# mLSTM gates with one chunk of one head per partition, and the running maximum taken from chunk maxima and a scan over chunk ends

## The edit

The gates are still made in one block ahead of the chunk loop, but each tile now holds one chunk of one head per partition: 64 partitions by 128 tokens. The bias is added first, on VectorE, in the layout of the load, for which it is broadcast to 128 partitions. Two transposes give the rows. The cumulative sum and the running maximum are scans over 128 tokens in each of the 64 partitions. The last elements of both are turned into one row on one partition, where four scans of 16 steps, one for each head, give A at the end of every chunk; two small rows are turned back into a column, and one maximum with it gives A. A is turned to token-major and then, with 16 transposes, to the 4x2048 rows that the chunk loop reads. Five more TensorE instructions turn the four results and broadcast the weight of the old state, whose tile has its two inner axes exchanged. The exponentials of ScalarE take the chunk's constant as their bias.

```diff
-        wold=sb("wold", [128, NH, NC])
+        wold=sb("wold", [128, NC, NH])
...
+            R=NC*NH
...
             def _(sp):
                 with nc.allow_non_contiguous_dma(reason="short rows of gates"):
                     sp.dma_start(zg[:], zt[:, :, Z_MI:Z_MI+8]).then_inc(loaded, 16)
-                    sp.dma_start(bias[:, 0:1], i_b.rearrange("l h -> h l")).then_inc(loaded, 16)
-                    sp.dma_start(bias[:, 1:2], f_b.rearrange("l h -> h l")).then_inc(loaded, 16)
+                sp.dma_start(bias[:, 0:NH], i_b.to_broadcast([128, NH])).then_inc(loaded, 16)
+                sp.dma_start(bias[:, NH:2*NH], f_b.to_broadcast([128, NH])).then_inc(loaded, 16)
...
             @block.tensor
             def _(pe):
-                pe.wait_ge(loaded, 64)
-                pe.wait_ge(made, 10)
+                pe.wait_ge(made, 6)
+                pe.wait_ge(biased, 2)
+                nc.tensor.transpose(ps[0:R, 0, 0:C], flat(gf[:]), ident[:]).then_inc(turned, 1)
+                nc.tensor.transpose(ps[0:R, 1, 0:C], flat(gi[:]), ident[:]).then_inc(turned, 1)
+                pe.wait_ge(v, 4)
+                nc.tensor.transpose(ps[0:1, 2, 0:R], b[:, C-1:C], ident[0:R, 0:R])
+                nc.tensor.transpose(ps[0:1, 2, R:2*R], top[:, C-1:C], ident[0:R, 0:R]).then_inc(ends_turned, 1)
+                pe.wait_ge(rows_ready, 2)
+                for q in range(2): t=nc.tensor.transpose(ps[0:R, 3, q:q+1], flat(mp[:, q]), ident[0:1, 0:1])
+                t.then_inc(cols_turned, 1)
+                pe.wait_ge(A_made, 1)
+                nc.tensor.transpose(ps[:, 4, 0:R], Ac[:], ident[0:R, 0:R]).then_inc(A_turned, 1)
+                pe.wait_ge(AT_ready, 1)
+
                 for c in range(NC):
-                    nc.tensor.transpose(ps[0:NH, c//4, (c%4)*128:(c%4)*128+128], zg[:, c, 0:4], ident[:])
-                    t=nc.tensor.transpose(ps[0:NH, 4+c//4, (c%4)*128:(c%4)*128+128], zg[:, c, 4:8], ident[:])
-                t.then_inc(turned, 1)
+                    t=nc.tensor.transpose(ps[0:NH, c//4, (c%4)*128:(c%4)*128+128], AT[:, c*NH:(c+1)*NH], ident[:])
+                t.then_inc(A_rows, 1)
                 pe.wait_ge(exp_done, 4)
-                for q, r in enumerate((a, win, en, ws)):
-                    for c in range(NC):
-                        nc.tensor.transpose(ps[:, 0, (q*NC+c)*NH:(q*NC+c+1)*NH], r[:, c*C:(c+1)*C], ident[0:NH, 0:NH])
-                for h in range(NH):
-                    t=nc.tensor.matmul(ps[:, 1, h*NC:(h+1)*NC], sel[:, h], Wo[:], start=True, stop=True)
-                t.then_inc(cols_ps, 1)
+                for q, r in enumerate((a, win, en, ws)): nc.tensor.transpose(ps[:, 5, q*R:(q+1)*R], r[:],
+                        ident[0:R, 0:R])
+                nc.tensor.matmul(ps[:, 6, 0:R], unit[:], flat(Wo[:]), start=True, stop=True).then_inc(cols_ps, 1)
             @block.scalar
             def _(act):
                 nc.scalar.preload_act_table_set(LN_EXP)
-                act.wait_ge(loaded, 64)
-                act.wait_ge(turned, 1)
-                nc.scalar.activation(I[:], ps[0:NH, 0:4].rearrange("h b n -> h (b n)"), ACT.Identity,
-                        bias=bias[:, 0:1]).then_inc(biased, 1)
-                nc.scalar.activation(Fg[:], ps[0:NH, 4:8].rearrange("h b n -> h (b n)"), ACT.Identity,
-                        bias=bias[:, 1:2]).then_inc(biased, 1)
-                act.wait_ge(biased, 2)
-                nc.scalar.activation(E[:], Fg[:], ACT.Abs).then_inc(absd, 1)
-                act.wait_ge(absd, 1)
-                nc.scalar.activation(E[:], E[:], ACT.Exp, scale=-1.0).then_inc(ln1p, 1)
-                act.wait_ge(ln1p, 1)
-                nc.scalar.activation(L[:], E[:], ACT.Ln, bias=1.0).then_inc(ln1p, 1)
-                act.wait_ge(v, 9)
-                nc.scalar.activation(win[:], win[:], ACT.Exp).then_inc(exp_done, 1)
-                act.wait_ge(v, 10)
-                nc.scalar.activation(en[:], en[:], ACT.Exp, scale=-1.0).then_inc(exp_done, 1)
-                act.wait_ge(v, 11)
-                nc.scalar.activation(ws[:], ws[:], ACT.Exp).then_inc(exp_done, 1)
-                act.wait_ge(v, 12)
+                act.wait_ge(turned, 2)
+                nc.scalar.activation(E[:], ps[0:R, 0, 0:C], ACT.Abs).then_inc(logged, 1)
+                act.wait_ge(logged, 1)
+                nc.scalar.activation(E[:], E[:], ACT.Exp, scale=-1.0).then_inc(logged, 1)
+                act.wait_ge(logged, 2)
+                nc.scalar.activation(L[:], E[:], ACT.Ln, bias=1.0).then_inc(logged, 1)
+                act.wait_ge(rows_ready, 3)
                 nc.scalar.activation(Wo[:], Wo[:], ACT.Exp).then_inc(exp_done, 1)
+                act.wait_ge(cols_ready, 1)
+                nc.scalar.activation(ws[:], a[:], ACT.Exp, bias=mcol[:, 1:2]).then_inc(exp_done, 1)
+                act.wait_ge(A_made, 1)
+                nc.scalar.activation(win[:], Ac[:], ACT.Exp, scale=-1.0, bias=mcol[:, 0:1]).then_inc(exp_done, 1)
+                act.wait_ge(A_made, 2)
+                nc.scalar.activation(en[:], bA[:], ACT.Exp, scale=-1.0).then_inc(exp_done, 1)
             @block.vector
             def _(dve):
-                dve.wait_ge(ln1p, 2)
-                dve.wait_ge(made, 10)
-
-                nc.vector.scalar_tensor_tensor(out=L[:], in0=Fg[:], scalar=0.0, in1=L[:], op0=ALU.min,
+                V=nc.vector
+                dve.wait_ge(loaded, 64)
+                wide=lambda k: bias[:, k*NH:(k+1)*NH].rearrange("p (o h) -> p o h", o=1).to_broadcast([128, NC, NH])
+                V.tensor_tensor(gf[:], zg[:, :, NH:2*NH], wide(1), ALU.add).then_inc(biased, 1)
+                V.tensor_tensor(gi[:], zg[:, :, 0:NH], wide(0), ALU.add).then_inc(biased, 1)
+                dve.wait_ge(made, 8)
+                dve.wait_ge(logged, 3)
+                V.scalar_tensor_tensor(out=L[:], in0=ps[0:R, 0, 0:C], scalar=0.0, in1=L[:], op0=ALU.min,
                         op1=ALU.subtract).then_inc(v, 1)
                 dve.wait_ge(v, 1)
-                nc.vector.tensor_tensor_scan(b[:], reset[:], L[:], 0.0, ALU.mult, ALU.add).then_inc(v, 1)
+                V.tensor_tensor_scan(b[:], none[:], L[:], 0.0, ALU.add, ALU.add).then_inc(v, 1)
                 dve.wait_ge(v, 2)
-                nc.vector.tensor_tensor(a[:], I[:], b[:], ALU.subtract).then_inc(v, 1)
-                nc.vector.tensor_copy(ch(step)[:, 1:NC, 0:1], ch(b)[:, 0:NC-1, C-1:C]).then_inc(v, 1)
-                dve.wait_ge(v, 4)
-                nc.vector.tensor_tensor_scan(A[:], step[:], a[:], 0.0, ALU.add, ALU.max).then_inc(v, 1)
-                dve.wait_ge(v, 5)
-                nc.vector.tensor_tensor(Mp[:, 1:NC], ch(b)[:, 0:NC-1, C-1], ch(A)[:, 0:NC-1, C-1],
-                        ALU.add).then_inc(v, 1)
-                nc.vector.tensor_copy(Wo[:], ch(A)[:, :, C-1]).then_inc(v, 1)
+                V.tensor_tensor(a[:], ps[0:R, 1, 0:C], b[:], ALU.subtract).then_inc(v, 1)
+                dve.wait_ge(v, 3)
+                V.tensor_tensor_scan(top[:], none[:], a[:], -3e38, ALU.add, ALU.max).then_inc(v, 1)
+                V.memset(step[:, 0], 0.0).then_inc(v, 1)
+                V.memset(mp[:, 0, 0], 0.0).then_inc(v, 1)
+                dve.wait_ge(ends_turned, 1)
+                V.tensor_copy(flat(step[:])[:, NH:R], ps[0:1, 2, 0:R-NH]).then_inc(v, 1)
                 dve.wait_ge(v, 7)
-                nc.vector.tensor_copy(reset[:, 0:1], b[:, 0:1]).then_inc(v, 1)
-                nc.vector.tensor_tensor(ch(win), Mp[:].rearrange("h (c o) -> h c o", o=1).to_broadcast([NH, NC,
-                        C]), ch(A), ALU.subtract).then_inc(v, 1)
-                nc.vector.tensor_tensor(en[:], b[:], A[:], ALU.add).then_inc(v, 1)
-                nc.vector.tensor_tensor(ch(ws), ch(a), Wo[:].rearrange("h (c o) -> h c o", o=1).to_broadcast([NH,
-                        NC, C]), ALU.subtract).then_inc(v, 1)
+                ends=ps[0:1, 2, R:2*R].rearrange("p (c h) -> p c h", h=NH)
+                for h in range(NH): V.tensor_tensor_scan(Ae[:, :, h], step[:, :, h], ends[:, :, h], 0.0, ALU.add,
+                        ALU.max).then_inc(v, 1)
                 dve.wait_ge(v, 11)
-                nc.vector.tensor_tensor(Wo[:], Mp[:], Wo[:], ALU.subtract).then_inc(v, 1)
+                V.tensor_tensor(mp[:, 0, 1:NC], Ae[:, 0:NC-1], step[:, 1:NC], ALU.add).then_inc(rows_ready, 1)
+                V.tensor_scalar(mp[:, 1], Ae[:], -1.0, None, ALU.mult).then_inc(rows_ready, 1)
+                dve.wait_ge(rows_ready, 2)
+                V.tensor_tensor(Wo[:], mp[:, 0], Ae[:], ALU.subtract).then_inc(rows_ready, 1)
+                dve.wait_ge(cols_turned, 1)
+                V.tensor_copy(mcol[:], ps[0:R, 3, 0:2]).then_inc(cols_ready, 1)
+                dve.wait_ge(cols_ready, 1)
+                V.tensor_scalar(Ac[:], top[:], mcol[:, 0:1], None, ALU.max).then_inc(A_made, 1)
+                dve.wait_ge(A_made, 1)
+                V.tensor_tensor(bA[:], b[:], Ac[:], ALU.add).then_inc(A_made, 1)
```

(58 more changed lines are left out.)

## What the kernel has to compute

```python
def mlstm(q, k, v, ig, fg):            # ig, fg: (B, S, NH) gate pre-activations, S=2048, NH=4
    lfc = jax.nn.log_sigmoid(chunk3(fg))
    def step(carry, xs):               # one chunk
        C, n, m = carry
        qb, kb, vb, ib, lf = xs
        b = lax.cumsum(lf, axis=2)
        dmat = b[..., :, None] - b[..., None, :] + ib[..., None, :]
        dmat = jnp.where(causal, dmat, -jnp.inf)
        m_inter = b + m[..., None]
        m_j = jnp.maximum(m_inter, dmat.max(-1))
        w_inter = jnp.exp(m_inter - m_j)
        ...
        h = num / jnp.maximum(jnp.abs(den), jnp.exp(-m_j))[..., None]
        b_last = b[..., -1]
        g = b_last[..., None] - b + ib
        m_new = jnp.maximum(b_last + m, g.max(-1))
        w_old = jnp.exp(b_last + m - m_new)
        w_s = jnp.exp(g - m_new[..., None])
        ...
```

## Where the time went without the edit

| what | value |
|---|---|
| time, median of 3 runs (lowest to highest) | 6463.23 us (6462.46 to 6465.07) |
| the profiled execution's own time | 6470.3 us |
| its span in the profile | 6468.5 us |
| busy share of the span: TensorE / VectorE / ScalarE / GpSimd | 92% / 36% / 18% / 19% |
| gates block: first load issued to first instruction of the next block | 3179.16 to 3233.23 us |
| in 3179 to 3233 us: TensorE / VectorE / ScalarE / GpSimd busy | 13.97 / 21.20 / 16.65 / 5.59 us |
| first transpose of the chunk loop | 3240.34 us |
| last chunk's store issued | 3437.2 us |

### Its profile

How to read it: one execution, slowest core, us unless ns; L and a number is a source line. 1 busy time by engine, 2 the same in 40 slices (tenths; PEclk the granted TensorE clock), 3 DMA queues, 4 the chain that set the end, 5 groups by cost and what they waited for, 6 DMA issues and landing times. The chain is left out here.

```text
span 6468.5 us, 72815 instructions
## 1 busy us (share of the span) xinstructions
PE 5941.5 (92%) x23539; PEld 2908.6 (45%) x23539; DVE 2322.3 (36%) x5654; ACT 1188.9 (18%) x2717; POOL 1208.8 (19%) x1181
## 2 busy tenths in 40 slices
PE   7995999999999899898777999996999999999992
PEld 1553455555454466566564444443333333333330
DVE  0301568776787444344462212212111111111112
ACT  0302111111211033233352111111101011010102
POOL 0000000000000389888400000000111111111110
PEclk9997999999999999999898999998999999999996
DMA  6522433233322322222155211214867566887676
GB/s 255 172 66 60 143 116 111 87 124 117 109 87 95 105 87 84 89 81 91 39 179 191 78 65 65 78 58 165 296 230 272 181 231 241 306 317 280 241 266 260
DMA packets 314574, 990.10 MB, mean 153 GB/s; under 512 B 35080, under 2 KB 136302, under 8 KB 263182
## 3 DMA queue, kind: packets, MB, share of 16 engines
q1 hardware_dynamic: 267552, 822.72, 34.8%
q0 software_dynamic: 42544, 157.05, 8.6%
q10 hardware_dynamic: 4160, 6.91, 0.3%
HBM read 825.88 MB, written 160.71 MB: 153 GB/s over the span
## 5 line engine op out<-in xcount | busy, mean ns | idle before, releaser
L1010 PE MATMUL idx_ps<-idx_w_in_ring,idx_hT_tiles 128*128 128x440 f32 x3584 | 1348.6, 535 | 0.7 <-DMA idx_hT_tiles<-h_tiles 0.7
L2045 PE MATMUL ex_ps<-ex_w_gate_up,ex_xT 128*64 128x512 f32 x5248 | 1152.9, 595 | 37.8 <-DMA ex_w_gate_up<-in_w_gate_up_dram 35.5
L1010 PEld LDWEIGHTS idx_ps<-idx_w_in_ring,idx_hT_tiles 128*128 128x128 f32 x3584 | 674.8, 190 | 662.5 <-issue 660.3
L1678 PE MATMUL op_ps<-op_w_out,op_yT 128*128 128x512 f32 x2048 | 902.5, 595 | 11.5 <-issue 9.2
L2045 PEld LDWEIGHTS ex_ps<-ex_w_gate_up,ex_xT 128*64 128x64 f32 x5248 | 369.4, 137 | 761.5 <-issue 699.6
L1099 DVE TENSOR_SCALAR_CACHE_REDUCE idx_equal<-idx_isc,idx_threshold_bits 128x384 bf16<-128x384 f32 (+13 forms) x434 | 642.0, 1479 | 15.5
L1678 PEld LDWEIGHTS op_ps<-op_w_out,op_yT 128*128 128x128 f32 x2048 | 381.5, 190 | 454.4 <-issue 451.9
L2061 PE MATMUL ex_ps<-ex_w_down,ex_actT 128*64 128x512 f32 x2624 | 580.3, 594 | 5.2 <-issue 3.2
L2114 DVE TENSOR_TENSOR ex_gate_sig<-ex_ps,ex_sigmoid 128x256 f32<-128x256 f32 x82 | 34.8, 425 | 1107.9 <-ACT ex_sigmoid L2085 1107.9
L1231 POOL TENSOR_SCALAR att_ada_w_ring<-att_ada_w_ring,silu_c 128x512 f32<-128x512 f32 x256 | 397.5, 1562 | 37.4 <-DMA att_ada_w_ring<-in_ada_w_dram 33.0
L312 PE MATMUL in_acc<-in_w_in_ring,in_hT 128*128 128x420 f32 x1024 | 365.9, 519 | 3.1 <-DMA in_w_in_ring<-in_w_in_dram 3.1
(11 more groups left out here) (326 smaller groups left out, 5318.6 us busy)
## 6 DMA issues: line engine op xcount, KB each, us to landing
ex_w_gate_up<-in_w_gate_up_dram SPq DMA_DIRECT2D x256, 1024.0 KB, 12.6
ex_w_down<-in_w_down_dram SPq DMA_DIRECT2D x128, 1024.0 KB, 7.9
idx_hT_tiles<-h_tiles SPq DMA_DIRECT2D x114, 1024.0 KB, 5.2
att_ada_w_ring<-in_ada_w_dram POOLq DMA_DIRECT2D x128, 512.0 KB, 4.1
mod_ada_w_ring<-in_ada_w_dram SPq DMA_DIRECT2D x8, 4096.0 KB, 25.1
idx_w_in_ring<-in_w_in_dram SPq DMA_DIRECT2D x7, 3520.0 KB, 14.9
z<-idx_z_stage SPq DMA_DIRECT2D x112, 220.0 KB, 5.2
in_w_in_ring<-in_x_dram SPq DMA_DIRECT2D x16, 1024.0 KB, 7.9
```

The lines of the kernel that those rows point to most:

```text
L1010: t=nc.tensor.matmul(ps[:, Z_BANK+j, 0:ZN2], hT[:, j, k], wz[:, cb%2, k], start=(k==0), stop=(k==KD-1))
L1678: m=nc.tensor.matmul(ps[:, n], yT[:, j, k], w[:, k, n*512:(n+1)*512], start=(k==0), stop=(k==KD-1))
L2045: m=nc.tensor.matmul(ps[g*64:(g+1)*64, GU].rearrange("p (u c) -> p u c", u=2), xT[:, j, k, h*64:(h+1)*64], w[:, :, g], start=(k==0), stop= ...
```

## On the chip

The edit hardly moved the run time (-0.4%).

The changed kernel takes 6443.68 us (median of 8 runs, 6423.72 to 6446.11), against 6464.65 us before (8 runs, 6460.49 to 6469.98). The medians differ by 21 us. The ratio of the means is 0.996, with a 95% interval of 0.995 to 0.9971, which is 26 us with an interval from 19 to 32 us. The changed kernel's own times are not close together: five of the eight lie between 6442.9 and 6446.1 us, the others at 6436.9, 6434.5 and 6423.7.

The account below looks back on a forecast made before the run. The prediction took the un-overlapped gates block to bound the gain: its chain's terms sum to 14.8 us instead of 48.1, so 33.3 us go from 6464.65 us, with the loop unchanged, giving 6431 us, range 6424 to 6438.

Parts of the forecast that it names:

- Nothing overlaps the gates block: Gates block ahead of the chunk loop: operations wait in turn, so the kernel loses whatever its 48.1 us chain loses.
- The new chain: Gates block from landing of the last load to the next block: 14.8 us instead of 48.1, so 33.3 us go.
- The scans over 128 elements: Gates block: one scan over 128 tokens takes about 0.35 us, where one over 2048 takes 4.41.
- the four short scans: Gates block: four short scans together with three row steps take 1.1 us.
- the 16 transposes: Gates block, after A is turned and copied: its 16 transposes take up to 3.4 us.
- the copy of A: Near the end of the gates block: the copy, still 4x2048, takes 2.3 us.
- The handoffs from engine to engine: Gates chain, some twenty handoffs: named among the largest doubts, 0.2 us more on each is 4 us.
- The chunk loop stays as it is: Chunk loop: it reads the same values, from another address only for the old state's weight; no size given.
- a colder TensorE at its start: Start of the chunk loop: a colder TensorE may cost or give back one or two us.
- The strongest way to slower: Chunk loop: clock stays at its lower level throughout, adding some 100 us, to about 6530; chance of slower 0.02.
- The address of the old state's weight: Chunk loop: the old state's weight is read from another address, with the same values; no cost was given.

## Afterwards

### Why the prediction was right in the gates block and wrong in the sum

| trace | gates block, us | chunk loop, us | clock in the loop | rest of the kernel, us |
|---|---|---|---|---|
| changed, padded to the old length | 53.8 | 200.8 | 0.91 | 6212.5 |
| changed, padded by 1.7 us | 21.8 | 202.1 | 0.91 | 6209.3 |
| before | 54.1 | 204.0 | 0.90 | 6210.5 |
| changed, run again later | 20.2 | 214.2 | 0.85 | 6201.2 |
| changed, loads of the output gate waited for apart | 20.0 | 216.2 | 0.82 | 6213.4 |
| changed | 20.1 | 220.3 | 0.82 | 6203.2 |
| changed, TensorE kept busy | 20.1 | 202.6 | 0.92 | 6200.2 |
| before, TensorE kept busy | 54.1 | 199.5 | 0.94 | 6198.4 |

Each row is one profiled run. The last column is its span without the gates block and the chunk loop.

**The main cause of the measured 21 us:** the gates block is 34.0 us shorter (54.1 to 20.1 us). In the profiled run the chunk loop behind it gives 16.4 us of that back, because TensorE's granted clock falls to its lower level eight times in the middle of the loop (loop 204.0 us at a mean clock of 0.90 before, 220.3 us at 0.82 after). The medians show 13 us of the 34 missing, the means 8. How much of that is the loop in the runs without a profile isn't measured: the loop differs by up to 18 us between the traces of kernels with the short gates block and no added work, and the unchanged rest of the kernel by up to 15 us between all eight. With ten transposes per chunk added that nothing reads, which keep TensorE busy where it waited, the changed kernel took 6428.2 us instead of 6443.7, and its loop 202.6 us.

- *Nothing overlaps the gates block, so what its chain loses the kernel loses.* Right for the block: it gave its 34.0 us in full. With the old length padded back, the kernel took 6469.1 us beside 6467.3 for the kernel before.
- *The new chain takes 14.8 us from the landing of the loads, so 33.3 us go.* Right: it took 14.1 us. The scans over 128 elements took 0.42 us where 0.35 was taken, the four short scans 0.44 us together, the 16 transposes 3.57 (3.4), the copy of A 2.28 (2.3). The handoffs from engine to engine, feared to cost up to 4 us more, cost nothing above the sum.
- *The chunk loop stays as it is, and a colder TensorE at its start costs or gives back one or two us.* This is the step that failed: its size was wrong, and its place. At the start of the loop both kernels are alike: the lower level holds for 20.1 us from its first instruction in the trace before as in the one after. The cost came later, in the middle of the loop, and was 16.4 us in the trace. The median time is 21 us lower where the block gave 34, so about 13 us are missing there, and that carried it to 6443.7 us, out of the range of 6424 to 6438 us. The miss is 6 us, less than the kernel's own spread: run again later, the same kernel took 6435.5 us beside 6460.4 for the kernel before. There too 25 us arrive and not 34, and both intervals (19 to 32 and 15 to 32 us) end below 34, so part of the gain is lost in both.
- *The strongest way to slower: the clock stays at its lower level through the whole loop, 100 us, 2%.* The extreme didn't happen; a part of it did. The forecast allowed for a clock that is low through the whole loop or for a cost of one or two us at its start, and gave its range no room for the state between, in which one chunk after another has a fall. The warning was in the trace before: its own loop dips to 0.80 in one stretch of 20 us (3293 to 3313), though the row read for the forecast, 0.99 over 100 us, began where that dip ended. So the clock of this loop could fall without any change to the kernel.
- *The address of the old state's weight doesn't matter.* Right as far as the runs tell: its reader takes 478 ns on the mean in both traces, and the changed kernel with the old length has a loop of 200.8 us.

How the loop's length hangs on the clock can be seen in the table: the six traces without added work order themselves by the clock (0.91, 0.91, 0.90, 0.85, 0.82, 0.82 against 200.8 to 220.3 us), whichever gates block stands ahead. ScalarE and VectorE are busy for 110 to 111 and 136 to 137 us of the loop in all of them; it is TensorE's busy time that grows, from 154 to 173 us. By the mean clocks, the lower level holds for some 40 us of the loop before (0.10 missing of 204.0 us, doubled) and some 80 us of the changed kernel's 220.3, so 40 us more at the lower level cost 16 us.

In the section "HAM oscillation — how this bites in real kernels" of its page "TensorE: Matmul & The Clock Gate", the Trainium skill tells of a kernel whose clock falls once in every step of its loop, since TensorE waits in each for a transfer. The recurrence agrees with the changed kernel's trace, in which the clock falls eight times and most chunks there take 12.7 to 14.8 us, those without a fall 10.8 to 11.1. The cause is another one here: with TensorE no longer waiting for the output-gate load, no wait of TensorE for a load was left behind the first chunk, and the loop still took 216.2 us.

**What stays open.** Whether the changed kernel falls into this pattern more often than the one before, and why. With the short gates block and no added work there are four traces (two of the changed kernel, one padded by 1.7 us, one with the output-gate load waited for apart): three have a long loop and one a short one. Both traces with the old length and no added work have a short one. That is too few to tell. The times of the kernel before are spread as well, 6458.7 to 6489.3 us in one set of 17 runs, and its trace has one such fall.

What starts a fall wasn't found either. A late load (0.98 us) stood ahead of the first fall in one trace and a wait for ScalarE (2.10 us) in another. In the two longest loops the falls begin 13.7 us apart, or twice that, about as long as a slowed chunk takes. And TensorE waits longer for ScalarE there, as in these rows of the changed kernel, where the clock falls at 3321.0 us, and of the kernel before, in a chunk without a fall:

```profile
3320.47 0.76 PE L627 MATMUL ml_ps<-ml_C_state,ml_qT 128*128 128x257 f32 x2 [2.33 <-ACT ml_intra L678]
...
3339.07 0.70 PE L600 MATMUL ml_ps<-ml_C_state,ml_qT 128*128 128x257 f32 x2 [1.46 <-ACT ml_intra L651]
```

That suggests that each slowed chunk brings the next fall, but it is argued and not shown: a wait of 2.10 us, up to 3373.7 us in the same trace of the changed kernel, was followed by none. That the moment at which the loop meets the clock decides in a given run is argued too. In its section "What's actually happening" the same page of the Trainium skill says that the same kernel has different numbers of slow matmuls from run to run, by the phase of the clock gate at its start; two traces of the changed kernel as it is, with eight and with four falls before the last chunks, agree with that, but no run here sets that phase.

### What to carry to other kernels

A chain of dependent small operations is priced by its length along the free axis: work that is 4 rows by 2048 should be spread over partitions, even if that takes more instructions on one engine (23 instead of 14 on VectorE here), and what it brings could be summed from the rows of the trace to within a microsecond. When such a change stands ahead of a loop in which TensorE has an idle stretch in every step, read the granted clock through the whole loop first, the worst stretch of it and not a good one, and give the range room for the clock; look at each single time and not only at the median, and at how far the unchanged rest of the kernel moves (15 us here). Where the clock falls again and again in a loop, a few transposes that nothing reads, put where TensorE waits anyway, are worth a try: here they came with 15 us less of 6444, a difference that is likely but not certain (the 95% intervals touch), and brought nothing beyond the noise in the kernel before.

### What the runs showed of the hardware that wasn't expected

- TensorE's granted clock fell eight times in the middle of a loop where its longest idle stretch in a chunk was 1.3 to 2.3 us and it was busy for some 79% of the time (173.5 of 220.3 us). With about 1.1 us more of each chunk filled, the one trace has a single fall before the last chunk (mean clock 0.92 instead of 0.82).
- More work on an engine came with a faster kernel: 150 more transposes, and 15.5 us less in the median (6428.2 against 6443.7, in two sets of runs; against the kernel before of the same set, 0.9938 with an interval from 0.9915 to 0.996, and 0.996 with one from 0.995 to 0.9971).
- A fall lengthens its chunk by about 1.5 to 3.5 us, and in the two longest loops (216.2 and 220.3 us) most chunks that follow have one too. In the trace before there was a single fall in the body, from 3290.9 to 3301.2 us, and no other until the last chunks.
- With no change to its code, the rest of the kernel took 6198.4 to 6213.4 us in the eight traces, so 15 us of a time of some 6450 say nothing of the change.
- Four scans of 16 elements on one partition take 0.44 us together, 0.11 each, so the serial part of a split scan is nearly free.
